# A decoder trunk in split fp32: the first seven-product slab of each feed-forward block starts without its wait for the gated chunk, its raw copy and first weight sum stand ahead of the last token tile

## What was changed

In `seven`, the wait for `hid_f` is skipped for the first such slab of a block (n = 2); later slabs keep it. For that slab, ScalarE's raw copy and VectorE's first weight sum leave `ffn` and stand in `norm_tail` of the norm before, between token tiles 2 and 3; in the kernel's first block, which has no norm before it, they stand at the head of `ffn`. The raw copy's own wait for an earlier slab is dropped where that earlier slab isn't a seven-product slab. In VectorE's `ffn` the low parts of the token sums move behind the weight work.

```diff
 def norm_tail(L, g):                      # ScalarE
                 root(L, 3)
                 if L < NORMS - 1:
                     high(L + 1, 2)
+                    if in_sums(g + 3):
+                        plain_blocks(g + 3)
                     high(L + 1, 3)
 
             def plain_blocks(g):
 
-                act.wait_ge(slab_done.sem, g - 1)
+                if in_sums(g - 1):
+                    act.wait_ge(slab_done.sem, g - 1)
...
             def ffn(layer, f):            # ScalarE
                 n0 = layer * S_LAYER + f * (S_FFN + S_MIX)
                 v = 2 * layer + f
-                for i in (0, 1):
-                    act.wait_ge(sum_ready.sem, 4 * v + i + 1)
-                    act.activation(sums_hi[i][:, :, :], sums_x[i][:, :, :], ACT.Copy).then_inc(*o.up(sum_hi_ready))
-                plain_blocks(n0 + 2)
-                for i in (2, 3):
+                if v == 0:
+                    plain_blocks(n0 + 2)
+                for i in range(4):
                     act.wait_ge(sum_ready.sem, 4 * v + i + 1)
                     act.activation(sums_hi[i][:, :, :], sums_x[i][:, :, :], ACT.Copy).then_inc(*o.up(sum_hi_ready))
                 sums_13(n0 + 2, True)
...
                 finish(L, 3)              # VectorE, norm_tail
                 if L < NORMS - 1:
                     low(L + 1, 2)
+                    if in_sums(g + 3):
+                        sums_13(g + 3)
                     low(L + 1, 3)
...
                 v = 2 * layer + f         # VectorE, ffn
+                if v == 0:
+                    sums_13(n0 + 2)
                 token_sums(v)
-                sum_low(v, 0)
-                sum_low(v, 1)
-                sums_13(n0 + 2)
                 plain_low(n0 + 2)
                 sum_2(n0 + 2)
+                sum_4(n0 + 2)
+                sum_low(v, 0)
+                low_13(n0 + 2)
+                sum_low(v, 1)
+                low_24(n0 + 2)
                 sum_low(v, 2)
-                sum_4(n0 + 2)
-                low_13(n0 + 2)
                 sum_low(v, 3)
-                low_24(n0 + 2)
                 dve.wait_ge(slab_done.sem, n0 + 2)
...
-                pe.wait_ge(hid_f.sem, hid_f.val(layer, 22 * f + n - 1))     # TensorE, seven
+                if n > 2:
+                    pe.wait_ge(hid_f.sem, hid_f.val(layer, 22 * f + n - 1))
                 pe.wait_ge(w_lo.sem, 2 * g + 1)
                 multiply(bank(0)[:, first], a, 0, a11).then_inc(product.sem, 1)
```

## The program it belongs to

```python
D_MODEL, SEQ, DEPTH, D_FF = 1024, 512, 2, 2816

def swiglu(x, w_gu, w_down):
    g, u = jnp.split(x @ w_gu, 2, axis=-1)
    return (jax.nn.silu(g) * u) @ w_down

def reference(x, ...):
    for l in range(DEPTH):
        x = layer_norm(ALPHA * x + 0.5 * swiglu(x, ffn1_w_gu[l], ffn1_w_down[l]), ln_w[l, 0], ln_b[l, 0])
        mix = hybrid_mixer(x, ...)
        x = layer_norm(ALPHA * x + mix, ln_w[l, 1], ln_b[l, 1])
        x = layer_norm(ALPHA * x + 0.5 * swiglu(x, ffn2_w_gu[l], ffn2_w_down[l]), ln_w[l, 2], ln_b[l, 2])
    return x
```

## Where the time went without the edit

| | |
|---|---|
| median of three runs | 2360.7 us (2360.57 to 2362.52) |
| profiled execution | 2362.68 us |
| its span in the trace | 2360.9 us |
| TensorE busy | 2329.8 us, 99% of the span |
| VectorE busy | 1566.9 us, 66% |
| ScalarE busy | 970.1 us, 41% |
| mean granted TensorE clock | 0.994 of full speed |
| chain that ended last | TensorE 97%, VectorE 2%, issue 1% |

### One profiled run, no edit

One profiled execution on the slowest core, in us unless ns is written; L12 is line 12 of the kernel. 1 busy time (PEld: TensorE's weight loads), 2 busy tenths in 40 slices (PEclk: granted clock), 3 DMA queues, 4 the chain that ended last, 5 costly groups with the idle time before them and its releaser, 6 DMA issues.

```text
span 2360.9 us, 34887 instructions
## 1 busy us (share of the span) xinstructions
PE 2329.8 (99%) x14416; PEld 2098.5 (89%) x14416; DVE 1566.9 (66%) x2262; ACT 970.1 (41%) x1497; POOL 19.1 (1%) x16
## 2 busy tenths in 40 slices
PE   8999999999999999999999999999999999999998
PEld 8999888888888899998899998898888888999987
DVE  7888546554654688883588883565455637888834
ACT  5445324434442344443244443243344433444521
POOL 0000300000000000000000000000000000000000
PEclk9999999999999999999999999999999999999999
DMA  5333434323233333333233333243223233233332
GB/s 152 108 108 108 147 105 134 94 72 99 89 94 119 113 90 106 101 116 107 89 90 103 101 120 107 87 139 101 79 94 98 90 107 125 76 104 108 121 111 73
DMA packets 295053, 247.08 MB, mean 105 GB/s; under 512 B 13136, under 2 KB 256880, under 8 KB 294896
## 3 DMA queue, kind: packets, MB, share of 16 engines
q1 hardware_dynamic: 294352, 244.34, 33.5%
q10 hardware_dynamic: 544, 0.52, 0.1%
HBM read 238.51 MB, written 6.31 MB: 104 GB/s over the span
## 4 chain that ended last, share of the span: by engine, by line
PE 97%; DVE 2%; issue 1%; ACT 0%; DMA 0%; DVEq 0%
PE main L1581 10%; PE main L1583 10%; PE main L1582 10%; PE side L1735 6%; PE side L1736 6%; PE side L1737 6%; PE main L1736 6%; PE main L1735 6%; PE main L1737 6%; PE main L1687 5%; PE main L1689 5%; PE main L1688 5%; PE side L1688 4%; PE side L1689 4%; PE side L1687 4%; PE main L1670 1%
## 5 line engine op out<-in xcount | busy, mean ns | idle before, releaser
L990 DVE TENSOR_TENSOR wl<-raw,wh 128x1024 fp32r<-128x1024 f32 (+2 forms) x277 | 305.8, 1146 | 447.9 <-ACT wh L649 447.6
L649 ACT ACTIVATE wh<-raw 128x1024 fp32r<-128x1024 f32 (+2 forms) x277 | 260.8, 994 | 319.2 <-PE side L1689 175.2
L1581 PE MATMUL main<-xh,wh 128*128 128x512 f32 x848 | 334.4, 394 | 0.0
L1583 PE MATMUL main<-xl,wh 128*128 128x512 f32 x848 | 330.4, 390 | 0.0
L1582 PE MATMUL main<-xh,wl 128*128 128x512 f32 x848 | 330.2, 389 | 0.0
L733 ACT ACTIVATE wh<-tw 128x1024 fp32r<-128x1024 f32 x80 | 84.8, 1059 | 254.2 <-PE side L1737 130.4
L1583 PEld LDWEIGHTS main<-xl,wh 128*128 128x128 f32 x848 | 159.1, 188 | 33.7
L1581 PEld LDWEIGHTS main<-xh,wh 128*128 128x128 f32 x848 | 159.2, 188 | 33.3 <-issue 0.3
L1582 PEld LDWEIGHTS main<-xh,wl 128*128 128x128 f32 x848 | 159.3, 188 | 31.8
L1735 PE MATMUL side<-sum_hi,wh 128*128 128x256 f32 x640 | 183.3, 286 | 0.0
L1736 PE MATMUL side<-sum_hi,wl 128*128 128x256 f32 x640 | 183.2, 286 | 0.0
(11 more groups left out here) (302 smaller groups left out, 5726.0 us busy)
## 6 DMA issues: line engine op xcount, KB each, us to landing
raw<-gu SPq DMA_DIRECT2D x326, 256.0 KB, 4.0
raw<-w_in SPq DMA_DIRECT2D x100, 512.0 KB, 4.6
raw<-down SPq DMA_DIRECT2D x80, 512.0 KB, 4.6
raw<-w_branch SPq DMA_DIRECT2D x24, 512.0 KB, 4.6
raw<-w_out SPq DMA_DIRECT2D x16, 512.0 KB, 4.3
raw<-w_in SPq DMA_DIRECT2D x28, 256.0 KB, 3.3
raw<-gu SPq DMA_DIRECT2D x13, 512.0 KB, 6.2
raw<-down SPq DMA_DIRECT2D x16, 256.0 KB, 2.8
```

The source lines that it names most:

```text
L649: ins = act.activation(put(wh[block_of(g)]), get(raw[slot]), ACT.Copy)
L990: ins = V.tensor_tensor(put(wl[b]), get(raw[slot]), f32(put(wh[b])), ALU.subtract)
L1581: T.matmul(out, hi, rh(k), start=k == 0, stop=False)
L1583: ins = T.matmul(out, hi, rl(k), start=False, stop=k == kk - 1)
```

## A guess before measuring

The prediction took TensorE to bound the kernel. Its stops (17.6 us) and the low clock behind them (9.8 us) were to go, 27.4 us together, for a time of 2333.5 us, range 2330.5 to 2340 us.

## Measured

The edit saved 1.1% of the run time.

| | before | after |
|---|---|---|
| median | 2362.28 us | 2335.25 us |
| profiled execution | 2362.68 us | 2335.44 us |
| its span in the trace | 2360.9 us | 2333.7 us |
| TensorE busy | 2329.8 us | 2319.9 us |
| span less TensorE busy | 31.1 us | 13.8 us |

The ratio of the times is 0.9888 (95% interval 0.9873 to 0.9904): the change made the kernel about 26 us faster. Both medians are of five runs; the kernel before had been timed again beside the new one. One of its five (2546.99 us) was disturbed; the ratio leaves it out, and the median of the other four is 2361.5 us.

What follows compares the result with a forecast made beforehand.

Steps and rivals of the forecast that it cites:

- The main cause: First seven-product slab of each feed-forward block: TensorE stands still 4.0 to 4.5 us until VectorE has written the gated chunk.
- The idle term: TensorE's stops before the first seven-product slab, three of 4.5 us and one of 4.0 us, go: 17.6 us.
- The clock term: Behind each stop, 27 matmuls run at the low clock, costing 2.4 us; over four blocks 9.8 us goes.
- The two terms: TensorE's stops and the low clock behind them: 17.6 + 9.8 = 27.4 us, all on the path.
- No new pause inside the slab: First seven-product slab: the last token sum, about 853.4, is in time; the fourth product starts at about 855.3.
- The way to a slower kernel: Late raw chunk holds back the last tile's copies; TensorE pauses earlier and at the fourth product: about 2367 us; slower 0.01.

Runs made afterwards that it cites:

- the one profiled run with pauses of 2.7 to 2.9 us: Changed kernel, with TensorE waiting at n = 2 for the last low part of the token sums before the slab's first product: 2351.78 us, ratio 0.9961.
- the kernel with pauses of 3.3 us: Changed kernel with the wait for the gated chunk put back at n = 2: 2358.07 us, ratio 0.9984.

## Review

### Why the prediction was right

The prediction forecast 2333.5 us (2330.5 to 2340); measured were 2335.25 us, from 2361.5 us before without the disturbed run (ratio 0.9888, 0.9873 to 0.9904).

**The main cause.** In each of the four feed-forward blocks TensorE stopped for 4.0 to 4.5 us before the first seven-product slab, waiting for a gated chunk that this slab doesn't use: the chunk is read from the PSUM banks `main` (`hp<-main`), and the slab writes the banks `side`. Each seven-product slab waits for the chunk two before its own, whose banks it overwrites, and not for the one just before it; at n = 2 that is the first chunk, which stands in other banks. Behind the stop its granted clock was at the lower level (1.2 GHz against 2.4) for some 5 us. Both are gone. With nothing changed but the wait, in the old order, the kernel took 2336.04 us (ratio 0.9893, 0.9878 to 0.9907); with the new order and the wait kept it took 2358.07 us. The wait is the cause, and the order adds at most about a microsecond.

**The idle term, forecast at 17.6 us.** That was the length of the four stops. TensorE's idle time in the span fell by 17.3 us; the stops are gone whole, and the wait at the start of the kernel was 0.2 us longer. The stop of the first block stood in the list of waits under "issue" and not under VectorE's chunk. It belonged to the sum all the same, since the first of that block's two gated chunks (x2 below) was written from 34.80 to about 35.5, and TensorE went on at 35.59. In the kernel before:

```profile
34.80 1.28 DVE L1173 SCALAR_TENSOR_TENSOR hp<-main,sil 128x512 f32<-128x512 f32 x2
...
35.59 0.55 PE L1735 MATMUL side<-xh,wh 128*128 128x256 f32 x1 [4.00 <-issue]
```

**The clock term, forecast at 9.8 us.** That was four times what the slow matmuls behind the second block's stop cost. TensorE's busy time for the same matmuls fell by 9.9 us in the profiled runs; the low clock had lasted from 4.7 to 5.9 us, by block. This term was also tried on its own. With the pause filled by 36 unused matmuls a block and the wait kept, the kernel took 2352.5 us, 8.8 us less than the kernel before beside it, and the first 5.5 us of the slab held 46 matmuls at a clock of 1.00. The rival, that the arriving weights slow the matmuls, is out: they arrived at 191 GB/s in that run too, and at up to 186 GB/s with the change, where 48 matmuls ran. The Trainium skill, "TensorE: Matmul & The Clock Gate", Part 1 on the HAM clock gate, says that this gate's ratio is binary, half rate or full rate. The traces agree: steps of 0.21 us from matmul to matmul behind a stop and 0.12 us elsewhere, and means such as 0.53 or 0.69 only where a stretch holds some of both. In the kernel before, second block, the 5.5 us with a mean of 0.53 come apart so (stretches with their columns as above, then TensorE's timeline):

```profile
855.50:860.60 5.10, 5.05 (x24) 5.08 (x24) 3.79 (x4) 1.03 (x2) 0.00 (x0) 0.50 0.73 208
860.70:861.00 0.30, 0.30 (x5) 0.30 (x5) 0.00 (x0) 0.04 (x1) 0.00 (x0) 1.00 0.02 7
```

```profile
856.12 0.41 PE L1737 MATMUL side<-xl,wh 128*128 128x256 f32 x1
856.33 0.41 PE L1735 MATMUL side<-xh,wh 128*128 128x256 f32 x1
```

**The base of the sum.** The two terms, 27.4 us together, came from one profiled execution of 2362.68 us, and the prediction took them off a median of 2360.7 us. Taken off their own execution they give 2335.3 us, which is what was measured; that difference of 2.0 us accounts for the 1.75 us by which the forecast was too low. Executions of the kernel before differ by their clock: in the 13 timed beside the experiments, those with a mean granted clock of 0.995 took 2360.1 to 2360.9 us, those with 0.994 took 2361.3 to 2362.6 us, and those with 0.993 took 2363.0 to 2363.2 us.

**No new pause inside the slab.** The forecast put the last low weights of the slab 0.1 us, and the last low token sum 2.4 us, behind TensorE's start on it, against 4.3 us for the fourth product, the first of the two readers. Measured in the second block: 0.4 and 2.6 us behind the start at 844.51. TensorE stood nowhere in that slab. This step was easier than the prediction made it: in the old order, with the wait skipped, only the second product stood, for 0.28 us, in three of the four blocks. So the forecast was right about the new order and silent about how little of the gain hangs on it.

**The way to a slower kernel, forecast as late raw weights.** The rival was that they hold back the last token tile, at about 2367 us, a price given without its working. In blocks 2 to 4 it did not come about: in the second, VectorE's first weight sum ran without a wait from 829.81 to 831.01, and the last token tile's low part followed at once. In the first block it did, in part, and the prediction had not looked there. VectorE stood 3.33 us for the raw chunk, ahead of token sums whose operands were in:

```profile
20.63 1.23 DVE L1105 TENSOR_TENSOR tw<-raw 128x1024 f32<-128x1024 f32 x1 [3.33 <-DMA raw<-gu]
...
33.98 2.35 DVE L1151 TENSOR_TENSOR sum_lo<-sum_x,sum_hi 128x1024 fp32r<-128x1024 f32 x2
36.25 1.28 DVE L1177 SCALAR_TENSOR_TENSOR hp<-main,sil 128x512 f32<-128x512 f32 x2
```

Its gated chunk came at 36.25 and not, as before, at 34.80. It cost nothing, but the margin shrank. TensorE had started the slab at 31.92. The fourth product, which reads the third token sum, begins 3 x 1.44 = 4.3 us later, at about 36.2, and that sum's low part was done at about 35.2, half way through the two instructions shown together. The fifth, which reads the last sum, begins at about 37.7; that one was done at 36.3. The margins are 1.0 and 1.4 us there, against 2.8 and 3.1 us in the second block. With the wait put back it showed: the first block's pause was 4.9 us, longer than the 4.0 us of the old order. The Trainium skill, "TensorE: Matmul & The Clock Gate", section "Architectural detail: the array is 16× 32×32, not 1× 128×128", says that ScalarE's and VectorE's queues are strictly first in, first out. The 3.33 us agree: the token sums stood behind the sum that waited.

**What stays open.** Whether the order is worth anything by itself was not settled by the times: 2335.25 us and, in the old order with the wait skipped, 2336.04 us were not timed side by side, and the intervals of their ratios overlap. The traces show a loss that only the old order has, some 0.36 us in each of three blocks, 1.1 us in all.

### What to carry to other kernels

Ask of each wait on the busiest engine what the next instructions read and overwrite; a loop's wait can be needless in its first turn, and here the first turn was the only one where TensorE stood for it. Price a pause of TensorE at its length plus the slow matmuls behind it, where the clock shows them: here four pauses of 17.6 us cost 27.2 us of span. Take terms read from a profile off the time of that same execution, and not off a median. Work put at the head of an in-order queue, ahead of something that doesn't need it, needs its data there in every instance of the stage, the first one too.

### What the runs showed of the hardware

A pause of TensorE doesn't always bring the low clock. In the one profiled run with pauses of 2.7 to 2.9 us the granted clock stayed at 1.00 behind three of three; three runs of the same kernel without a trace had a mean clock of 0.997 against its 0.999 and took 1.3 to 4.4 us longer, so it is not shown that such a pause is always harmless. Behind three pauses of 3.33 us in one run the clock was 0.50, 0.69 and 1.00 over the next 5.5 us; behind the six profiled pauses from 4.0 to 4.9 us (four of the kernel before, the first block's in two of the others) it was 0.74 or less each time. Where the outcome changes from pause to pause, the times spread: ten runs of the kernel with pauses of 3.3 us lie 5.5 us apart, 2354.25 us at a mean clock of 0.997 to 2359.74 us at 0.995, and five of the kernel without pauses lie 0.6 us apart. One pause with the low clock behind it or without was worth about 2.5 us (9.9 us over four).
